# A fused backbone layer on eight cores: input weights in four pieces, copies moved to later slots, FFN weights spread over eight blocks

## The edit

The seven weight transfers of 512 columns become four: k and v in one tile, rk, r0 and r1 in one, q and rq by themselves. The transposes of x tiles 3 to 5 come one slot earlier, and tile 4, no longer 3 and 5, is modulated by ScalarE. The 60 copies start at slot 66 and come five in twelve slots. The bias table is loaded in two halves with a semaphore each. In SP's slot the modulation pieces are issued ahead of the x loads; for tiles 11 on these x loads also come two slots later. The squares and the scales of tiles 6 to 10 come nearer to their use. The FFN's eight weight pieces are issued one in nine steps, at steps 14, 23, ... 77, where they stood at steps 11 to 18. GpSimd's scaled copy of K in stage 2 also waits for the last group of stage 1.

```diff
--- before.py
+++ after.py
@@ -257,7 +257,10 @@
...
     T = region(0)
-    w1 = {kind: T("t_w1" + kind, [128, 8, 512], BF16) for kind in ("r1", "k", "v", "q", "rq", "rk", "r0")}
+    w1rq = T("t_w1rq", [128, 8, 512], BF16)
+    w1kv = T("t_w1kv", [128, 8, 1024], BF16)
+    w1q = T("t_w1q", [128, 8, 512], BF16)
+    w1r = T("t_w1r", [128, 8, 1536], BF16)
     hx_all = T("t_hx", [128, 2, 8 * 512], BF16)
...
@@ -369,11 +372,12 @@
...
     S0["a_hx"] = S0["row_a"].after(2)
-    w1_ld = {kind: Ev(nc.alloc_semaphore("w1_ld_" + kind)) for kind in ("k", "v", "rk", "r0", "r1", "q", "rq")}
+    w1_ld = {kind: Ev(nc.alloc_semaphore("w1_ld_" + kind)) for kind in ("kv", "r", "q", "rq")}
     war_ld = slots("war_ld", 3)
-    S1 = sems("btab_ld xy_ld oT_st p_ip a_ip v_ip g_qk p_S v_T a_P p_PV p_ot a_ot a_z v_z p_sf a_sf s0_st sf_st")
+    S1 = sems("xy_ld oT_st p_ip a_ip v_ip g_qk p_S v_T a_P p_PV p_ot a_ot a_z v_z p_sf a_sf s0_st sf_st")
     x_ld = slots("x_ld", 5)
+    btab_ld = slots("btab_ld", 2)
     rope_ld = slots("rope_ld", 2)
...
@@ -398,7 +402,7 @@
...
     for one, n_one, two in (("p_xt", 34, "p_up"), ("p_qt", 32, "p_dn"), ("a_ss", 34, "a_c0"), ("a_xn", 34, "a_si"),
-                            ("a_qT", 32, "a_sq2"), ("v_hx", 31, "v_c1"), ("v_sf", 70, "v_c2"), ("v_rec", 64, "v_gd"), ("v_on", 64, "v_y"),
+                            ("a_qT", 32, "a_sq2"), ("v_hx", 32, "v_c1"), ("v_sf", 70, "v_c2"), ("v_rec", 64, "v_gd"), ("v_on", 64, "v_y"),
                             ("g_ms1", 34, "g_ms2"), ("g_rs1", 34, "g_rstd2"), ("g_kzf", 35, "g_x2")):
...
@@ -411,7 +415,8 @@
...
-    W1COL = {"q": 0, "k": 512, "v": 1024, "rq": 1536, "rk": 2048, "r0": 2560, "r1": 3072}
+    W1OF = {"q": ("q", w1q, 0), "k": ("kv", w1kv, 0), "v": ("kv", w1kv, 512), "rq": ("rq", w1rq, 0),
+            "rk": ("r", w1r, 0), "r0": ("r", w1r, 512), "r1": ("r", w1r, 1024)}
...
@@ -433,10 +438,9 @@
...
             pool1_rs(w, m)
-        for kind in ("k", "v", "rk", "r0", "r1", "q", "rq"):
-            c0 = W1COL[kind]
-            w.e.dma_start(out=w1[kind][:, :, :], in_=w_in_d[:, c0:c0 + 512].rearrange("(k p) n -> p k n", p=128)
-                          ).then_inc(w1_ld[kind].sem, 16)
+        for piece, dst, c0, n in (("kv", w1kv, 512, 1024), ("r", w1r, 2048, 1536), ("q", w1q, 0, 512), ("rq", w1rq, 1536, 512)):
+            w.e.dma_start(out=dst[:, :, :], in_=w_in_d[:, c0:c0 + n].rearrange("(k p) n -> p k n", p=128)
+                          ).then_inc(w1_ld[piece].sem, 16)
         for m in range(3, 6):
...
@@ -548,7 +552,7 @@
...
         n_, i_ = divmod(m - 2, 4)
-        x_at[i_ if n_ == 0 else 25 + 4 * i_ if n_ == 1 else slot0(n_ - 1) + 7 * i_] = m
+        x_at[i_ - 1 if n_ == 0 else 25 + 4 * i_ if n_ == 1 else slot0(n_ - 1) + 7 * i_] = m
     for t in range(32):
...
@@ -605,7 +609,7 @@
...
-    ACT_HX = (1, 3, 5)
+    ACT_HX = (1, 4)
...
@@ -724,17 +728,22 @@
...
                               ).then_inc(S0["gbc_st"].sem, 16)
-            m = x_at.get(s + 1, 0)
-            if 5 <= m < 32:
-                sp1_x(w, m + 2)
             if s == 42:
...
                     sp1_war(w, n)
+            for n in ad_slot.get(s - 1, ()):
+                if n + 3 < 128:
+                    sp1_war(w, n + 3)
+            if 5 <= x_at.get(s + 1, 0) < 11:
+                sp1_x(w, x_at[s + 1] + 2)
+            if 11 <= x_at.get(s - 1, 0) < 32:
+                sp1_x(w, x_at[s - 1] + 2)
             if s == 18:
...
                 w.wait_ge(S0["row_a"], 2)
-                w.e.dma_start(out=btab[:, :, :, :, :].rearrange("p t e h q -> p (t e h q)"), in_=rpbg_d[:, :]
-                              ).then_inc(S1["btab_ld"].sem, 16)
+                for ct in range(2):
+                    w.e.dma_start(out=btab[:, ct, :, :, :].rearrange("p e h q -> p (e h q)"),
+                                  in_=rpbg_d[:, ct * NE * 128:(ct + 1) * NE * 128]).then_inc(btab_ld[ct].sem, 16)
             kind, n, t = groups[s - 2] if 2 <= s < NS + 2 else (None, 0, 0)
...
@@ -755,10 +764,6 @@
...
                 sp1_sf(w, s_at[s - 2] // 2)
-            for n in ad_slot.get(s - 1, ()):
-                if n + 3 < 128:
-                    sp1_war(w, n + 3)
-
...
@@ -871,12 +876,14 @@
...
             if s < 2:
-                act1_xn(w, x_at[s + 2])
+                act1_xn(w, s + 4)
             if s + 1 in x_at and x_at[s + 1] >= 6:
...
                 act1_sq(w, 5)
-            if s + 7 in x_at:
+            if s + 4 in x_at and x_at[s + 4] < 11:
+                act1_sq(w, x_at[s + 4])
+            if s + 7 in x_at and x_at[s + 7] >= 11:
                 act1_sq(w, x_at[s + 7])
...
@@ -937,13 +944,14 @@
...
         pb = banks[ring_bank(("g", s))]
-        w.wait_ge(w1_ld[kind], 16)
+        piece, w1, c0 = W1OF[kind]
+        w.wait_ge(w1_ld[piece], 16)
         hx_done(w, 1 if n == 8 else 4 * n + 5)
...
             for ko in range(8):
-                i = w.e.matmul(pb[:, 0:ntok], w1[kind][:, ko, t * 128:(t + 1) * 128], hx[:, ko, 0:ntok], start=(ko == 0), stop=(ko == 7))
+                i = w.e.matmul(pb[:, 0:ntok], w1[:, ko, c0 + t * 128:c0 + (t + 1) * 128], hx[:, ko, 0:ntok], start=(ko == 0), stop=(ko == 7))
         else:
...
@@ -951,7 +959,7 @@
...
                     tok = hx[:, ko, i_ // 2 * 256 + i_ % 2:i_ // 2 * 256 + 256:2]
-                i = w.e.matmul(pb[:, :], tok, w1[kind][:, ko, :],
+                i = w.e.matmul(pb[:, :], tok, w1[:, ko, c0:c0 + 512],
                                start=(ko == 0), stop=(ko == 7))
...
@@ -1192,7 +1200,7 @@
...
             return
-        w.wait_ge(S1["btab_ld"], 16)
+        w.wait_ge(btab_ld[tt // 3], 16)
         w.wait_ge(S1["s0_st"], 16)
...
@@ -1351,13 +1359,15 @@
...
                 pool1_qk(w, s)
-            if s % 3 == 0 and 30 <= s < 30 + 180:
-                pool1_wb(w, s // 3 - 10)
+            if 66 <= s < 210 and (s - 66) * 5 % 12 < 5:
+                pool1_wb(w, (s - 66) * 5 // 12)
             if s >= NS:
...
                 pool1_kzf(w, s_at[s + 1] // 2)
-            if s + 5 in x_at:
+            if s + 3 in x_at and 6 <= x_at[s + 3] < 11:
+                pool1_rs(w, x_at[s + 3])
+            if s + 5 in x_at and x_at[s + 5] >= 11:
                 pool1_rs(w, x_at[s + 5])
...
@@ -1924,6 +1934,7 @@
...
         K2_ok(w, j)
+        w.wait_ge(S1["p_ip"], NS)
         w.wait_ge(S2["p_st"], 2 * j)
...
@@ -2319,8 +2330,8 @@
...
                 pool5_drain(w, F)
-            if 11 <= F < 19:
-                pool5_wu(w, F - 11)
+            if 14 <= F < 86 and F % 9 == 5:
+                pool5_wu(w, F // 9 - 1)
             q = F // 11
...
                 pool5_out(w, q - NB5 - 1)
```

## The program it belongs to

```python
sh1, sc1, g1, sh2, sc2, g2 = split(silu(c) @ w_ada + b_ada, 6)
hx = rmsnorm(x, norm1_g) * (1 + sc1) + sh1            # context tokens: with c_ctx
xq, xk, xv, xrq, xrk, xrv, xrg, xga, xgb = split(hx @ w_in)   # 5 x 512, 4 x 1024
o_na = neighbourhood_attention(xq, xk, xv, rpb, kc, vc)       # 8 x 16 window and all context keys
o_ret = layernorm(retention_fwd + retention_bwd) * silu(xrg)  # chunks of 128, rotary q and k
m = sigmoid(xga) * (o_na @ w_proj_na) + sigmoid(xgb) * (o_ret @ w_proj_ret)
x = x + g1 * (m @ w_out)
hx2 = rmsnorm(x, norm2_g) * (1 + sc2) + sh2
u = conv3(hx2 @ w_up) + conv_b                        # width 2 x 2816, over tokens
a, val = split(u, 2)
x = x + g2 * ((silu(a) * val) @ w_down)
return rmsnorm(x, final_norm_g)
```

## Baseline

| | before |
|---|---|
| time, median of 3 | 2445.0 us (2396.3 to 2552.1) |
| time of the profiled execution | 2390.6 us |
| span of its slowest core (core 5) | 2389.1 us |
| spans of the other cores | 2372.1 to 2387.4 us |
| granted TensorE clock, all cores | 0.981 to 0.987 |
| busy: PE, DVE, ACT, POOL | 2265.0, 1418.5, 1084.7, 987.0 us |
| share of PE on the chain that ended last | 83% |
| moved by DMA | 311.6 MB, mean 130 GB/s |

### Its profile

One profiled execution on the slowest core, in us unless ns is written; L12 is line 12 of the kernel. 1 busy time (PEld: TensorE's weight loads), 2 busy tenths in 40 slices (PEclk: granted clock), 3 DMA queues, 4 the chain that ended last, 5 costly groups with the idle time before them and its releaser, 6 DMA issues.

```text
span 2389.1 us, 49325 instructions; the slowest of 8 cores (2372.1 to 2389.1 us)
## 1 busy us (share of the span) xinstructions
PE 2265.0 (95%) x15770; PEld 1293.0 (54%) x15770; DVE 1418.5 (59%) x2943; ACT 1084.7 (45%) x1658; POOL 987.0 (41%) x1582
## 2 busy tenths in 40 slices
PE   6888998998987999999999998989999999999998
PEld 2444544554555777777777774434444444444443
DVE  1367767776775455555555546767778445554462
ACT  3355655665666333333333334555656223432241
POOL 1133223322223665556556544534434334433433
PEclk9999999999997999999999999999999999999999
DMA  9987677777738444443443362996342312233112
GB/s 255 212 176 151 164 175 171 167 173 168 172 120 251 121 121 128 126 118 111 127 135 108 89 197 82 130 156 99 63 101 77 113 62 87 78 113 113 53 60 97
DMA packets 286460, 311.64 MB, mean 130 GB/s; under 512 B 108592, under 2 KB 236608, under 8 KB 284736
## 3 DMA queue, kind: packets, MB, share of 16 engines
q1 hardware_dynamic: 260624, 272.30, 40.0%
q0 software_dynamic: 25584, 36.18, 11.8%
HBM read 244.65 MB, written 112.47 MB: 149 GB/s over the span
## 4 chain that ended last, share of the span: by engine, by line
PE 83%; DMA 5%; DVE 3%; issue 3%; ACT 3%; SPq 2%; POOL 1%; DVEq 0%; ACTq 0%; POOLq 0%
PE psum_all L2088 24%; PE psum_all L2119 13%; PE psum_all L1652 9%; PE psum_all L954 9%; PE psum_all L1665 5%; PE psum_all L1715 5%; PE psum_all L1674 4%; PE psum_all L946 4%; DMA t_war<-w_ada 3%; PE psum_all L1661 2%; DMA t_h2b<-hx2T 2%; PE psum_all L467 1%; PE psum_all L1036 1%; DVE t_rtmp L1185 1%; DVE t_T L1208 1%
## 5 line engine op out<-in xcount | busy, mean ns | idle before, releaser
L2088 PE MATMUL psum_all<-t_h2b,t_wu 128*128 128x512 bf16 x2816 | 611.2, 380 | 7.8 <-DMA t_h2b<-hx2T 7.8
L2088 PEld LDWEIGHTS psum_all<-t_h2b,t_wu 128*128 128x128 bf16 x2816 | 275.7, 98 | 340.7 <-issue 10.2
L2140 ACT ACTIVATE t_ct<-psum_all,t_cv 128x512 f32<-128x512 f32 x352 | 271.5, 777 | 241.6 <-PE psum_all L2088 235.4
L2186 DVE SCALAR_TENSOR_TENSOR t_ct<-psum_all,t_cv,t_ct 128x512 f32<-128x512 f32 x352 | 259.9, 747 | 126.0 <-ACT t_ct L2140 126.0
L2193 DVE SCALAR_TENSOR_TENSOR t_ct<-psum_all,t_cv,t_ct 128x512 f32<-128x512 f32 x352 | 246.5, 742 | 0.0
L1652 PE MATMUL psum_all<-t_hx,t_wg 128*128 128x256 bf16 x1792 | 213.9, 273 | 0.0
L1772 ACT ACTIVATE t_th<-psum_all 128x512 f32<-128x512 f32 x128 | 76.4, 597 | 295.2 <-PE psum_all L1652 295.2
L1652 PEld LDWEIGHTS psum_all<-t_hx,t_wg 128*128 128x128 bf16 x1792 | 174.1, 98 | 25.6
L1872 DVE SCALAR_TENSOR_TENSOR t_m<-t_th,psum_all 128x512 f32<-128x512 f32 x128 | 87.9, 687 | 167.9 <-PE psum_all L1665 165.9
L785 ACT ACTIVATE t_PT<-t_T 128x512 bf16<-128x512 f32 (+1 forms) x192 | 114.5, 612 | 120.6 <-DVE t_T L1208 117.3
L2119 PE MATMUL psum_all<-t_wd,t_hTlo 128*128 128x512 bf16 x704 | 162.4, 379 | 0.0
(11 more groups left out here) (196 smaller groups left out, 3854.3 us busy)
## 6 DMA issues: line engine op xcount, KB each, us to landing
t_xt<-x SPq DMA_DIRECT2D x61, 512.0 KB, 5.3
t_war<-w_ada SPq DMA_DIRECT2D x128, 128.0 KB, 3.9
x<-t_x SPq DMA_DIRECT2D x32, 512.0 KB, 3.9
t_h2b<-hx2T SPq DMA_DIRECT2D x16, 1024.0 KB, 12.2
t_x1b<-x SPq DMA_DIRECT2D x32, 512.0 KB, 4.4
y<-t_x SPq DMA_DIRECT2D x32, 512.0 KB, 2.9
t_hTlo<-hT_lo SPq DMA_DIRECT2D x8, 1408.0 KB, 9.8
hT_lo<-t_hTA SPq DMA_DIRECT2D x6, 1408.0 KB, 13.7
```

The lines of the kernel that those rows point to most:

```text
L2088: i = w.e.matmul(banks[RB[(N2 + u) % 6]][:, 0:FB], wu[:, k, part * 1408 + fp * 128:part * 1408 + (fp + 1) * 128], h2b_r[q % 2][:, k, :], s ...
L2140: w.e.activation(ct_all[:, F % 3, part, 0:FB], banks[RB[(N2 + u) % 6]][:, 0:FB], AF.Identity, scale=cw[:, fch, 2:3], bias=cbias[:, fch:fch ...
L2186: w.e.scalar_tensor_tensor(ct[:, 1:FB + 1], pu[:, 0:FB], cw[:, fch, 1:2], ct[:, 1:FB + 1], ALU.mult, ALU.add).then_inc(S5["v_c1"].sem, 1)
```

## A guess before measuring

TensorE was taken to set the end in projection and FFN. 7.8 - 3 + 6 + 1, about 12 us off the profiled 2390.6 us and lowest timed 2396.3 us, gave 2384 us, range 2364 to 2425 us.

## Timing with the edit

Change in run time: +0.76%.

The changed kernel takes 2415.8 us (median of 5, 2410.7 to 2420.8). The ratio to the kernel before is 1.0076, with a 95% interval of 1.0042 to 1.0109: slower by some 18 us. Executions in which a die ran disturbed are left out of this ratio and of what follows, as they hold the kernel before's median of 2445.0 us above its undisturbed 2396.3 to 2398.6 us. Its profiled execution took 2410.7 us, with spans of 2398.0 to 2409.1 us on the cores (2372.1 to 2389.1 us before) and granted clocks of 0.979 to 0.982.

The account below looks back on a forecast made before the run.

Parts of the forecast that it names:

- the balance for the projection: Input projection ahead of 700 us: modulation pieces issued earlier, against a quarter more copies in their stretch; net 6 us less.
- The FFN: In the FFN behind 1440 us: 7.8 us wait for hidden tokens taken back, 3 us wait expected ahead of the ninth block.
- The start: At the kernel's start: the same bytes in fewer, longer rows; 1 us of gain, give or take 5 us.
- The strongest way to the other side: Ahead of FFN's ninth block last piece 15 us late; in projection modulation pieces 15 us more; less 7.8; about 2418 us.

Follow-up runs that it names:

- second profile of the changed stage 1: The changed kernel with the FFN's eight weight pieces one in seven steps instead of one in nine, stage 1 as changed: ratio 1.0068 (1.0035 to 1.0100).

## Afterwards

### Why the prediction was wrong on the direction, and what cost the time

The forecast was 2384 us, 12 us faster; measured were 2415.8 us, slower by 0.76%, some 18 us. The time lies in the range given (2364 to 2425 us), the direction was missed. In the profiles the first gate matmul of stage 2 ("the gates" below) starts at 773.6 us where it started at 755.8 us, 17.8 us later (means of the cores).

**The main cause is the denser copies.** Moving the 60 weight copies from one in three slots (30 to 207) to five in twelve (66 to 210), alone in the kernel before, makes it slower by a ratio of 1.0057 (1.0038 to 1.0077) and brings stage 2's gates 14.1 us later; taking only this back in the changed kernel makes the gates 13.4 us earlier, of 17.8 us lost, and 11.3 us earlier against a second profile of the changed stage 1. The mechanism shows in the chain that ended last, from 240 to 700 us: its transfers of over 5 us take 54 us before (mean of the cores), 91 us with the copies alone, 86 us in the changed kernel and 62 us in the changed kernel without the denser copies. With the copies alone nearly all of it is modulation pieces (`t_war`, the 128 KB transfers whose contents VectorE sums up all through stage 1), and VectorE's waits for those go from 27.4 to 48.4 us on one core. VectorE does the attention's score additions in the same list, and TensorE waits for them. That it is the density was shown by the same density from slot 30 on, all else as changed: the gates then start 20.5 us later than before, after the kernel has been 30 us behind and has made up 9 us once the copies had ended. Part of the loss is TensorE's granted clock, which averages 0.954 up to 760 us with the denser copies against 0.961 before, about 5 us by an estimate (0.007 of 760 us); it was not separated from the waits.

**The step that failed** was the balance for the projection, a gain of 6 us. It named the cost (a quarter more copies beside the modulation pieces, at a DMA share of 0.73) but gave it no price, and set the gain of the earlier issue above it. The trace of before had a hint of the price: on the chain it spent 9 to 17 us a time on the modulation pieces of core 5, where a piece's median landing was 4.1 us, so some pieces already took far longer than most. Measured, the denser copies cost 22 us between some 250 us and the end of stage 1 where they stand alone, after their later start had gained 7 us. The Trainium skill, DMA: Bandwidth & Descriptors, section Queues, rings and completion order, says that each DMA engine round-robins between the queues that have work, a packet at a time; by that rule more time with a copy in flight is more time in which SP's small transfers get part of an engine. The traces agree as far as they show it: in the stretch from 240 to 650 us the share of DMA time goes from 0.72 to 0.74 to 0.78 to 0.80, and the median landing of a piece from 4.1 to 4.5 us to 4.3 to 5.1 us, by core. It is less the median than the late ones that changed: from 240 to 550 us 7 of 77 pieces took over 10 us to land before, 10 of 74 in the changed kernel.

**Modulation pieces first in SP's slot** was taken for a pure gain. Its effect on the waits is real but it is an exchange. On the chain, from 240 to 700 us, the pieces fall from 90 us (copies alone) to 26 us (changed kernel), and the store of the retention state takes 60 us in their place. On one core, with both in place, VectorE waits 29.5 us for pieces and ScalarE 35.8 us for the store of the retention state; with the old order and the new copies 40.5 and 4.2 us. SP issues in order, and each piece waits for VectorE to free its buffer, so what stands behind it in the slot, the store among them, goes out later. With the old order the gates started 6.0 us earlier, or 3.9 us against the second profile of the changed stage 1; that kernel has only two times, 2395.0 and 2402.2 us, so how much the whole gains by it stays open. Everything but the denser copies, this order included, brings the gates only 4.4 us later than before, of which 2.5 us come ahead of the first key group.

**The FFN** term was mis-sized. The wait of 7.8 us for hidden tokens did go, on six cores, with 0.7 and 2.3 us left on the other two. But 3 us were set for the last piece of `w_down`, and seven cores waited 5.6 to 15.4 us for it. The sum behind the 3 us gave the piece 38 us to read and 38 us of lead, and left GpSimd's lag of a step or two (3.5 to 7 us) out of the number although it named it. On one core the piece did take 38.4 us, but it was issued 10.6 us, three steps, behind TensorE's start of that block (1740.6 against 1730.0 us), so the lead was 27.5 us, and TensorE waited 11.2 us. Whether the whole FFN gained stays open: it went from 938.6 to 941.0 us (means of the cores), where 4.8 us of gain were forecast, but other profiles of kernels with the same FFN gave 934.5 to 940.4 us, and on the one chip where both kinds were profiled it took 934.5 us spread and 937.2 us as before. With the pieces one in seven steps the wait for `w_down` went on every core, and a wait of 3.5 to 9.4 us for hidden tokens came on seven; the load waited for was issued 5.1 us behind the last piece, which overlapped the one before it.

**The start** was forecast at 1 us of gain, give or take 5 us; it cost 2.9 us. With four transfers the first key group (the first projection that uses these weights) starts at 59.2 us, with seven at 56.3 us as before, all else as changed; five profiles with four lie at 58.7 to 59.4 us, three with seven at 56.3 to 56.9 us. The packets of GpSimd's queue in the first 100 us fell from 7274 to 4160 for the same 7.34 MB written, and the modulation weights on SP's queue landed in 25.6 us in place of 23.9 us (medians on core 2). All the while the cores moved fewer bytes in a second, 272 to 282 GB/s from 20 to 40 us against 286 to 294 before. Why merged transfers move less is not shown.

**The strongest way to the other side** in the prediction was this outcome: a late last piece, and denser copies that hold up the modulation pieces, with 2418 us. It was right in both mechanisms, and the failure was to leave it out of the likeliest case. That its sum lies so close is partly luck: it counted 7 us of loss for the FFN, where 2.4 us were measured in this pair of profiles and a gain of 2.7 us between two others from one chip, and nothing for the start, which lost 2.9 us. The halves of the bias table were expected to do nothing, and no wait for them shows.

What stays open: the parts undone one by one (13.4 for the copies, 6.0 for the order, 4.6 for the weights) add to 24 us where 17.8 were lost. Each comes from one profiled execution of each kernel. A kernel whose stage 1 is that of the changed kernel has its gates at 771.5 us and not at 773.6 us, so such a mean is good to some 2 us; against it the three parts are 11.3, 3.9 and 2.5 us, and add to 17.7 us where 15.7 were lost. The order's and the weights' parts at the gates are thus hardly clear of the scatter; the copies' part is.

### What to carry to other kernels

Background transfers are priced by how much they crowd the short transfers that an engine waits for in the same stretch, not by whether their bytes fit: five copies in twelve slots instead of four cost 14 us net, as starting them later gained 7 us first and the denser stretch then lost 22 us. When a burst is spread out, count for the last piece the issuer's lag (10.6 us here), and look at which load is issued just behind a large piece. Moving a waiting transfer to the head of an in-order queue only makes sense after asking which stores stand behind it.

### What the runs showed of the hardware

Merging seven transfers with cast into four slowed DMA as a whole while it lasted. From 20 to 40 us the cores moved 272 to 282 GB/s with four, 286 to 294 before and 291 to 300 with seven in the changed kernel, at a share of 1.00 to 1.03 in all three. The other profiles agree: 273 to 284 GB/s with four, 294 to 299 with seven. Fewer and longer rows had been expected to help.

Background copies that are denser by a quarter left the median landing of a 128 KB piece nearly as it was (4.5 to 4.6 us from 240 to 550 us) and made the late ones more frequent (over 10 us: 7 of 77 before, 9 to 10 of 71 to 74). The median does not show what such copies cost; the steps on the chain do.

Core 2 reached the FFN 9 to 19 us after the other cores in the changed kernel, its last piece of `w_down` landed in 30.4 us where the others took 32.7 to 42.6 us, and it alone did not wait. That a core has it easier when it runs behind is not borne out: with seven weight transfers the core that reached the FFN first, at 1441.1 us, had that piece in 31.5 us and the last, at 1452.0 us, in 31.1 us, while others took up to 42.9 us.
